# Modulation pieces of two row tiles by 512 columns, twelve of them in a place of their own, and two activation buffers in the projection stage of a hybrid decoder layer

## The chip, the cores and the metric

The kernel runs on the 8 cores of one Trainium2 chip. Every core runs the same program on its own inputs, and no core waits for another. The metric is the device time of the slowest core in microseconds, as the median of several executions. Each core has TensorE (matmuls), VectorE, ScalarE, GpSimd and SyncE, which here only issues DMAs, and 16 DMA engines that serve the queues of all of them.

## The reference

One layer of a decoder with adaptive layer norm: a vector c gives six modulation vectors, and both sub-layers are normalised, scaled and shifted by them.

```python
mod = jnp.einsum('bd,de->be', jax.nn.silu(c), w_ada) + b_ada          # 1024 -> 6 * 1024
sh_m, sc_m, gt_m, sh_f, sc_f, gt_f = [m[:, None, :] for m in jnp.split(mod, 6, axis=-1)]
h = _rmsnorm(x, g_pre_mix) * (1.0 + sc_m) + sh_m
z = jnp.einsum('btd,de->bte', h, w_in)
q, k, v, xr, gr = jnp.split(z, SPLITS, axis=-1)
...
x = x + gt_m * _rmsnorm(mix, g_post_mix)
h = _rmsnorm(x, g_pre_ffn) * (1.0 + sc_f) + sh_f
gate, up = jnp.split(jnp.einsum('btd,df->btf', h, w_ffn_in), 2, axis=-1)
f = jnp.einsum('btf,fd->btd', jax.nn.silu(gate) * up, w_ffn_out)
x = x + gt_f * _rmsnorm(f, g_post_ffn)
```

Between the two pieces lie differential attention over q, k and v and a gated linear recurrence (a width-4 convolution, two gates, a scan) over xr and gr. There are 2048 prompt tokens of width 1024 and 8 decode samples, one for each core. A core owns 256 prompt tokens and one sample, but projects k, v and xr for all tokens up to its own, padded to 2048.

## The kernel before

The program has three stages in a row: `projection`, `attention`, `channel_mixing`. The change lies in `projection`. Its products run in float32r with weight and activation each split into a high and a low part, so a product of 128 x 128 by 256 columns takes three matmuls.

**Groups and tiles.** The tokens come in 8 groups g of 256 (NG). For a group TensorE computes ten output tiles in the order of TILES: x0 to x3 (the recurrence's input), k0 to k3, v0 and v1; group 7 has also g and q tiles. An x or k tile takes 24 matmuls (`tile`, L371), and three PSUM banks take turns, so a tile waits until ScalarE has read the one three before it (`evac`, L502).

**What a group's activations go through.** SyncE loads x(g) into the one buffer `x` (L246) once VectorE has split group g-1. GpSimd sums the squares (L308), TensorE sums over partitions (`norm`, L352), ScalarE takes the root, VectorE the reciprocal and the product (`normalise`, L692), ScalarE modulates in eight steps (`modulate`, L490) and rounds (`round_h`, L495), VectorE takes the low part (`split_h`, L708, which counts `h_split`). All this for group g+1 happens while TensorE works on group g; `norm(g+1)` stands in TensorE's order after k2 of group 0, after k0 of group 1 and after x2 of the later ones (L87), and the tiles behind it wait for it. In the groups 0 and 1 VectorE normalises after `conv(g)`, later before it.

**Modulation.** The 1024 x 6144 matrix w_ada comes in 48 pieces of 128 x 1024 values (0.5 MB). Four pieces make a quad of 512 outputs. A piece is all eight row tiles of 128 by 128 columns. `modulation_piece` (L92) multiplies it with c, a matmul for each row tile, which go to four column groups of the array by turns (`32 * j`); ScalarE copies the quad's row (`read_rows`), TensorE turns it into columns and sums the four groups (`modulation_cols`), VectorE adds the bias (`read_cols`). Quads 0 to 3 (shift and scale of the first norm) are needed before the first tile; quads 4 to 9 run one in each of the groups 0 to 5, after k3 (QUAD_IN). The last two are loaded in `channel_mixing`, with the same function.

**Weights.** Twelve pieces of w_in (w0 to w11) are rounded by ScalarE (`round_w`, L456) and split by GpSimd (w1 to w3) or VectorE (`split_w`); they stay for all groups. Another eight come in group 7.

**The ring.** w_ada and w_in pieces share four slots `raw` (RR). RAW (L52) is the order of the loads; `load(n)` (L234) waits until piece n-4 has been used. The order in every queue is written out by hand and each engine executes its own in order. SyncE: piece 0, x(0), ada 1 to 3, w0, ada 4 to 15, w1 to w4, x(1), w5 to w11, and then a quad and an x for each group. ScalarE after its own small loads: rows(0), round w0, exponentials, rows(1), the root, rows(2), four tiles of modulation, the first half's rounding, rows(3), round w1 and w2, two tiles, the second half's rounding, round w3. VectorE: columns(0), split w0, the constants from its small loads, normalise(0), columns(1), and on. Tile 0 starts with the first half of h (`h0_split`) and waits for the second half (`h_split`) in its middle (L386).

Of the kernel before, what the change touches and what calls it, by code (L numbers as in the profile page):

```python
# [18 lines left out]
P = 128  # L19
# [63 lines left out]
def width(g):  # L83
    return W9 if g == LASTG else OWN
# [6 lines left out]

def modulation_piece(pe, c4, to, c, piece):  # L92
# [62 lines left out]
def projection(nc, mods, io):  # L155

    with ExitStack() as ctx:  # L157
# [3 lines left out]
        def buf(name, shape, dt=F32):  # L161
            return ctx.enter_context(nc.sbuf_tensor("a_" + name, shape, dt))
# [3 lines left out]
        raw = mods["raw"]  # L166
        w_v, w_lo = buf("w_v", [P, NW - 2 * LT, PIECE], F32R), buf("w_lo", [P, NW, PIECE], F32R)
# [30 lines left out]

        raw_in = [sem(f"raw_in{i}") for i in range(RR)]
        c_in, ident_in, k_in, x_in = sem("c_in"), sem("ident_in"), sem("consts_in"), sem("x_in")  # L200
        filled, ada_used, row_read, col_done, col_read = (
# [29 lines left out]
        def _(sy):  # L231
# [14 lines left out]
            def load_x(g):  # L246

                sy.wait_ge(h_split, g)
                sy.dma_start(x[:, :, 0:OWN], io["xT"][:, :, g * OWN:(g + 1) * OWN]).then_inc(x_in, 16)
                if g == LASTG:  # L250
                    sy.dma_start(x[:, :, OWN:W9], io["xs"]).then_inc(x_in, 16)
# [12 lines left out]
            for i in range(2 * LT):  # L264
# [24 lines left out]
        def _(pool):  # L289
# [18 lines left out]
            def sum_squares(g):  # L308

                W = width(g)  # L310
                pool.wait_ge(x_in, 16 * (g + 1 + (g == LASTG)))
                for half in range(2):
# [21 lines left out]
        def _(pe):  # L334
            def modulation_quad(n):

                if n >= 2:

                    pe.wait_ge(row_read, n if n >= ADA_FIRST // QUAD else n - 1)
                for c in range(QUAD):  # L340
                    i = QUAD * n + c
                    raw_wait(pe, RAW_AT["ada", i])
                    modulation_piece(pe, c4, prow(n), c, raw[:, RAW_AT["ada", i] % RR, :]).then_inc(ada_used, 1)

# [110 lines left out]
        def _(act):  # L455
# [205 lines left out]
        def _(dve):  # L661
# [46 lines left out]
            def split_h(g):  # L708
                W = width(g)
# [975 lines left out]
def layouts(i):  # L1685
# [17 lines left out]
    for m in range(KT):  # L1703
# [134 lines left out]
```

## Time and profile before

| what | value |
|---|---|
| median of 3 runs | 843.38 us |
| lowest and highest | 838.48 and 843.79 us |
| the profiled execution's own time | 838.48 us |
| its span, first to last instruction, slowest core (5) | 838.5 us |
| spans of the eight cores | 823.7 to 838.5 us |
| TensorE busy | 722.9 us (86%) |
| VectorE, ScalarE, GpSimd busy | 399.5, 402.0, 325.6 us |
| HBM read | 102.03 MB, 134 GB/s over the span |

The rows come from one profiled execution on core 5, in microseconds from the span's start. L numbers are lines of the kernel before. Busy is the time in which an engine executes; matmuls are pipelined, so a busy TensorE is not one at its peak. The granted clock (PEclk) is a share of full speed. SPq and ACTq rows are DMA issues on the queues of SyncE and ScalarE. In square brackets stands how long the engine was idle before the row and what released it.

### The profile page before, as it was taken

What the parts mean: (1) busy time and instruction counts of PE and PEld (TensorE: products, weight loads), DVE (VectorE), ACT (ScalarE), POOL (GpSimd) and SP (SyncE); (2) the same over time, 40 slices, a digit from 0 to 9 for tenths busy, and PEclk for the clock granted to TensorE, in tenths of its full rate; (3) what the DMA queues carried; (4) which work ended last, traced back from release to release, by engine and by line L of the source; (5) the groups of instructions that cost most, each with busy time, mean ns of one, the idle gap of its engine ahead of it and who ended that gap; (6) DMA issues with size and microseconds to landing.
All of it is one profiled execution on the core that took longest, in us unless ns stands there. A gap on an engine that the chain in (4) does not pass through costs nothing. (4 is left out here: it accounts for less than half of the span.)

```text
span 838.5 us, 13102 instructions; the slowest of 8 cores (823.7 to 838.5 us)
## 1 busy us (share of the span) xinstructions
PE 722.9 (86%) x5449; PEld 661.8 (79%) x5449; DVE 399.5 (48%) x530; ACT 402.0 (48%) x656; POOL 325.6 (39%) x175
## 2 busy tenths in 40 slices
PE   1678897969999999998993678799949999999994
PEld 0368797868989898988981456688949999999994
DVE  0435666381828191929470799963471222220003
ACT  0253553625655555563742655555663444444421
POOL 1235012142121304004001485323555888887842
PEclk9999998989999999999996898898988999999998
DMA  7856350505050505015668966064953556655301
GB/s 207 255 170 204 133 171 30 170 14 182 20 183 20 182 27 176 26 39 136 166 63 118 228 160 160 3 200 159 313 231 93 182 178 183 180 167 159 118 2 50
DMA packets 55725, 114.45 MB, mean 136 GB/s; under 512 B 9201, under 2 KB 32497, under 8 KB 54386
## 3 DMA queue, kind: packets, MB, share of 16 engines
q1 hardware_dynamic: 44898, 101.80, 42.3%
q10 hardware_dynamic: 10128, 9.72, 4.0%
q0 software_dynamic: 640, 2.10, 0.8%
q8 instruction: 43, 0.70, 0.4%
q14 instruction: 16, 0.13, 0.1%
HBM read 102.03 MB, written 10.52 MB: 134 GB/s over the span
## 5 line engine op out<-in xcount | busy, mean ns | idle before, releaser
L1421 PE MATMUL c_tile<-sb_h_hi,sb_w_hi 128*128 128x258 f32 x416 | 121.3, 291 | 8.0 <-DVE sb_h_lo L1655 7.5
L1421 PE MATMUL c_tile<-sb_h_lo,sb_w_hi 128*128 128x258 f32 x416 | 119.1, 286 | 0.0
L314 POOL TENSOR_TENSOR a_sq<-sb_x 128x1024 f32<-128x1024 f32 (+1 forms) x16 | 31.5, 1971 | 220.8 <-DMA sb_x<-xT 189.5
L1354 POOL TENSOR_TENSOR sb_w_o_lo<-sb_raw,sb_w_hi 128x1024 fp32r<-128x1024 f32 (+1 forms) x34 | 80.7, 2383 | 33.3 <-ACT sb_w_hi L1514 33.2
L403 PE MATMUL a_proj<-a_h_hi,sb_w_hi 128*128 128x256 f32 (+1 forms) x320 | 93.3, 292 | 0.0
L403 PE MATMUL a_proj<-a_h_hi,a_w_lo 128*128 128x256 f32 (+1 forms) x320 | 91.7, 287 | 0.0
L403 PE MATMUL a_proj<-a_h_lo,sb_w_hi 128*128 128x256 f32 (+1 forms) x320 | 91.7, 286 | 0.0
L1354 POOL TENSOR_TENSOR c_w_lo<-c_raw,sb_w_hi 128x1024 fp32r<-128x1024 f32 (+1 forms) x33 | 78.5, 2394 | 24.6 <-ACT sb_w_hi L1514 24.6
L1421 PEld LDWEIGHTS c_tile<-sb_h_hi,sb_w_hi 128*128 128x128 f32 x416 | 79.9, 192 | 9.5 <-DVE sb_h_lo L1655 7.6
L403 PE MATMUL a_proj<-sb_h_hi,sb_w_hi 128*128 128x256 f32 x256 | 77.4, 302 | 8.5 <-DVE sb_h_lo L780 3.8
L1421 PEld LDWEIGHTS c_tile<-sb_h_lo,sb_w_hi 128*128 128x128 f32 x416 | 80.4, 193 | 0.2
L403 PE MATMUL a_proj<-sb_h_hi,a_w_lo 128*128 128x256 f32 x256 | 76.1, 297 | 0.0
L403 PE MATMUL a_proj<-sb_h_lo,sb_w_hi 128*128 128x256 f32 x256 | 75.7, 296 | 0.0
L1421 PE MATMUL c_tile<-sb_h_hi,sb_w_o_lo 128*128 128x258 f32 x224 | 64.4, 287 | 0.0
L403 PEld LDWEIGHTS a_proj<-a_h_lo,sb_w_hi 128*128 128x128 f32 x320 | 62.3, 195 | 0.4
L403 PEld LDWEIGHTS a_proj<-a_h_hi,sb_w_hi 128*128 128x128 f32 x320 | 62.0, 194 | 0.7 <-ACT a_gr L518 0.2
L403 PEld LDWEIGHTS a_proj<-a_h_hi,a_w_lo 128*128 128x128 f32 x320 | 62.1, 194 | 0.0
L403 PEld LDWEIGHTS a_proj<-sb_h_hi,sb_w_hi 128*128 128x128 f32 x256 | 52.5, 205 | 9.6 <-DVE sb_h_lo L780 4.1
L151 POOL TENSOR_TENSOR sb_w_hi<-sb_raw,sb_w_hi 64x2048 fp32r<-64x2048 f32 x6 | 27.6, 4617 | 83.4 <-POOLq L157 66.4
L1675 DVE TENSOR_TENSOR c_ft<-c_sg,c_tile 128x258 f32<-128x258 f32 x22 | 9.3, 424 | 98.8 <-PE c_tile L1421 98.8
L1421 PE MATMUL c_tile<-sb_h_hi,c_w_lo 128*128 128x258 f32 x192 | 54.2, 282 | 0.0
L403 PEld LDWEIGHTS a_proj<-sb_h_lo,sb_w_hi 128*128 128x128 f32 x256 | 52.6, 206 | 0.3
(273 smaller groups left out, 1933.4 us busy)
## 6 DMA issues: line engine op xcount, KB each, us to landing
sb_raw<-w_ada SPq DMA_DIRECT2D x40, 512.0 KB, 9.5
sb_raw<-w_in SPq DMA_DIRECT2D x20, 512.0 KB, 7.7
sb_x<-xT SPq DMA_DIRECT2D x9, 1024.0 KB, 10.5
sb_raw<-kz SPq DMA_DIRECT2D x16, 512.0 KB, 9.2
sb_raw<-w_gate SPq DMA_DIRECT2D x12, 512.0 KB, 4.0
sb_raw<-w_up SPq DMA_DIRECT2D x12, 512.0 KB, 4.3
c_raw<-w_gate SPq DMA_DIRECT2D x10, 512.0 KB, 4.0
c_raw<-w_up SPq DMA_DIRECT2D x10, 512.0 KB, 4.8
```

The costliest lines, as they stand in the source:

```text
L151: e.tensor_tensor(k_st[DH:P, c, :], kraw[DH:P, c, :], k_st[DH:P, c, :].bitcast(F32), ALU.subtract).then_inc(mods["k_split"], 1)
L314: link(pool.tensor_tensor(sq[:, :, 0:W], xh, xh, ALU.mult))
L403: mm = pe.matmul(o, a, b, start=k == t == 0, stop=k == KT - 1 and t == 2)
L1354: return e.tensor_tensor(w_lo(n)[:, 0:size(n)], raw(n), w_hi(n)[:, 0:size(n)].bitcast(F32), ALU.subtract)
L1421: mm = pe.matmul(to[:, 0:W9], a[:, f], b[:, k, :], start=first and k == ks[0] and t == 0, stop=last and k == ks[-1] and t == 2)
L1675: dve.tensor_tensor(ft[:, f % 2, :], sg[:, f % 2, :], B[t % CB][:, 0:W9], ALU.mult).then_inc(gated, 1)
```

## The change

- w_ada is laid out anew: a piece is now two row tiles of 128 by the quad's 512 columns. `modulation_piece` takes piece i of a quad and issues two matmuls of 512 columns for row tiles 2i and 2i+1, to column groups 0 and 1 or 2 and 3. Before it issued eight of 128 columns.
- The pieces 4 to 15 (quads 1 to 3) go to a buffer `ada_early` of twelve pieces, without waiting for slots. It lies where `w_lo`, the low parts of w0 to w11, is kept later, so `split_w(i)` waits until piece 4+i has been used (`ada_used`). Each of the three quads has one semaphore, and TensorE waits for all four pieces of it. w0 to w3 take the ring's slots next after the first quad.
- There are two activation buffers x by turns; `load_x(g)` waits for the split of group g-2 instead of g-1. x(0) is asked for before the twelve pieces, x(1) after w4, x(2) after w11, and x(g+3) in group g.
- The quads 4 to 9 run in the groups 1 to 6 instead of 0 to 5.
- The SBUF set aside for software descriptors falls to 4096 bytes a partition.

```diff
-RAW = [("ada", i) for i in range(QUAD)] + [("w", 0)]
-RAW += [("ada", i) for i in range(QUAD, ADA_FIRST)] + [("w", i) for i in range(1, NW)]
+RAW = [("ada", i) for i in range(QUAD)] + [("w", i) for i in range(NW)]
...
-QUAD_IN = {g: ADA_FIRST // QUAD + g for g in range((ADA_LAST - ADA_FIRST) // QUAD)}
+QUAD_IN = {g + 1: ADA_FIRST // QUAD + g for g in range((ADA_LAST - ADA_FIRST) // QUAD)}
...
-    piece = piece.rearrange("p (k f) -> p k f", k=KT)
+def modulation_piece(pe, c4, to, i, piece):
+
+    piece = piece.rearrange("p (k f) -> p k f", k=2)
     for half in range(2):
-        for j in range(4):
-            mm = pe.matmul(to[32 * j:32 * j + 32, c * P:(c + 1) * P], c4[:, 4 * half + j, :],
-                           piece[:, 4 * half + j, :], start=half == 0, stop=half == 1)
+        k = 2 * i + half
+        j = k % QUAD
+        mm = pe.matmul(to[32 * j:32 * j + 32, :], c4[:, k, :], piece[:, half, :], start=k < QUAD, stop=k >= QUAD)
...
-        x, sq = mods["x"], buf("sq", [P, KT // 2, W9])
+        xs2, sq = [buf("x0", [P, KT, W9]), mods["x"]], buf("sq", [P, KT // 2, W9])
...
-                sy.wait_ge(h_split, g)
-                sy.dma_start(x[:, :, 0:OWN], io["xT"][:, :, g * OWN:(g + 1) * OWN]).then_inc(x_in, 16)
+                if g >= 2:
+                    sy.wait_ge(h_split, g - 1)
+                x = xs2[g % 2]
+                sy.dma_start(x[:, :, 0:OWN], io["xT"][:, :, g * OWN:(g + 1) * OWN]).then_inc(x_in[g % 2], 16)
...
-            load(0)
-            sy.dma_start(x[:, :, 0:OWN], io["xT"][:, :, 0:OWN]).then_inc(x_in, 16)
-            for n in range(1, ADA_FIRST + NW):
+            for n in range(RAW_AT["w", 0]):
+                load(n)
+            load_x(0)
+            for i in range(QUAD, ADA_FIRST):
+                sy.dma_start(ada_early[:, i - QUAD, :], io["w_ada"][i]).then_inc(ada_in[i // QUAD], 16)
+            for n in range(RAW_AT["w", 0], NW + QUAD):
                 load(n)
                 if n == RAW_AT["w", 4]:
                     load_x(1)
+            load_x(2)
...
-                if g + 2 < NG:
-                    load_x(g + 2)
+                if g + 3 < NG:
+                    load_x(g + 3)
...
             def split_w(i):
                 dve.wait_ge(w_rounded, i + 1)
+                if i < NW:
+                    dve.wait_ge(ada_used, QUAD + i + 1)
...
+                if 1 <= n < ADA_FIRST // QUAD:
+                    pe.wait_ge(ada_in[n], 16 * QUAD)
...
-    nc = _bacc.Bacc("TRN2", target_bir_lowering=False, num_devices=1)
+    nc = _bacc.Bacc("TRN2", target_bir_lowering=False, num_devices=1, dynamic_dma_scratch_size=4096)
```

The orders of ScalarE and VectorE stay as they were. SyncE's order at the start and over the first groups, before (`sb_raw` is the ring, `sb_x` and `a_x` the activation buffers):

```order
L232 DMA sb_ct<-cT 128x16
L243 DMA sb_raw<-w_ada 128x1024
L253 DMA sb_x<-xT 128x8x256
L243 DMA sb_raw<-w_ada 128x1024 x3
L243 DMA sb_raw<-w_in 128x1024
L243 DMA sb_raw<-w_ada 128x1024 x12
L243 DMA sb_raw<-w_in 128x1024 x4
L249 DMA sb_x<-xT 128x8x256
L243 DMA sb_raw<-w_in 128x1024 x7
L243 DMA sb_raw<-w_ada 128x1024 x4
L249 DMA sb_x<-xT 128x8x256
```

And now:

```order
L235 DMA sb_ct<-cT 128x16
L246 DMA sb_raw<-w_ada 128x1024 x4
L254 DMA a_x<-xT 128x8x256
L261 DMA a_ada_early<-w_ada 128x1024 x12
L246 DMA sb_raw<-w_in 128x1024 x5
L254 DMA sb_x<-xT 128x8x256
L246 DMA sb_raw<-w_in 128x1024 x7
L254 DMA a_x<-xT 128x8x256
L254 DMA sb_x<-xT 128x8x256
L246 DMA sb_raw<-w_ada 128x1024 x4
L254 DMA a_x<-xT 128x8x256
```

The first load of w_in stands behind sixteen pieces of w_ada instead of four, and three loads of x stand ahead of the first quad that runs beside the groups. TensorE's order up to the first tile, before:

```order
L97 MATMUL a_prow<-sb_raw,a_c 32x128 x32
L105 MATMUL a_pcol<-sb_col_pick,a_rows 128x2 x4
L97 MATMUL a_gate<-sb_raw,a_c 32x128 x32
L356 MATMUL a_norm<-a_ssum,sb_ones 128x256
L97 MATMUL a_prow<-sb_raw,a_c 32x128 x32
L105 MATMUL a_pcol<-sb_col_pick,a_rows 128x2 x8
L97 MATMUL a_gate<-sb_raw,a_c 32x128 x32
```

And now:

```order
L97 MATMUL a_prow<-sb_raw,a_c 32x512 x8
L104 MATMUL a_pcol<-sb_col_pick,a_rows 128x2 x4
L97 MATMUL a_gate<-a_ada_early,a_c 32x512 x8
L374 MATMUL a_norm<-a_ssum,sb_ones 128x256
L97 MATMUL a_prow<-a_ada_early,a_c 32x512 x8
L104 MATMUL a_pcol<-sb_col_pick,a_rows 128x2 x8
L97 MATMUL a_gate<-a_ada_early,a_c 32x512 x8
```

Nothing changes its place here; a quad is 8 matmuls of 512 columns instead of 32 of 128.

## Rows read from the trace of the kernel before

**Rows 1.** Busy time, granted clock, DMA share and GB/s of seven stretches (us, then engines)

```profile
0.00:18.00 18.00, 1.08 (x16) 0.66 (x16) 0.35 (x2) 1.50 (x2) 1.14 (x10) 1.00 0.83 213
22.00:31.50 9.50, 6.09 (x76) 4.09 (x78) 3.96 (x14) 2.52 (x5) 4.21 (x4) 1.00 0.74 238
31.50:45.00 13.50, 9.47 (x96) 6.42 (x96) 5.88 (x14) 5.06 (x9) 0.00 (x0) 1.00 0.98 289
114.40:163.00 48.60, 43.39 (x333) 40.16 (x332) 28.25 (x32) 22.40 (x40) 8.39 (x7) 0.93 0.38 114
163.00:213.80 50.80, 42.98 (x332) 39.73 (x332) 27.32 (x32) 22.58 (x40) 19.05 (x14) 0.93 0.31 109
213.80:254.60 40.80, 40.80 (x332) 37.88 (x332) 21.75 (x32) 22.55 (x40) 8.48 (x7) 1.00 0.31 104
336.40:374.40 38.00, 38.00 (x260) 35.40 (x259) 22.05 (x34) 21.88 (x40) 0.00 (x0) 1.00 0.08 29
```

**Rows 2.** Who waited for whom, 60 to 200 us: total, times, longest

```profile
PE a_norm L356 <- POOL a_ssum L323: 13.0, 2, 7.8
```

**Rows 3.** Timeline of GpSimd: start, us, what, idle before and its releaser

```profile
122.11 1.89 POOL L314 TENSOR_TENSOR a_sq<-sb_x 128x1024 f32<-128x1024 f32 x1 [37.07 <-DMA sb_x<-xT]
```

**Rows 4.** Timeline of ScalarE, 55 to 360 us

```profile
73.13 1.06 ACT L462 ACTIVATE sb_w_hi<-sb_raw 128x1024 fp32r<-128x1024 f32 x1 [10.31 <-DMA sb_raw<-w_in]
...
114.44 0.48 ACT L509 ACTIVATE a_xr<-a_proj,sb_valid 128x256 f32<-128x256 f32 x1 [0.58 <-PE a_proj L403]
...
147.60 0.47 ACT L547 ACTIVATE a_ti<-a_gate,a_lv 128x256 f32<-128x256 f32 x1
```

**Rows 5.** Timeline of all engines, 0 to 75 us

```profile
23.54 1.05 ACT L462 ACTIVATE sb_w_hi<-sb_raw 128x1024 fp32r<-128x1024 f32 x1
...
29.07 0.23 DVE L787 TENSOR_TENSOR a_ee<-a_ee 128x64 f32<-128x64 f32 x1 [1.54 <-DMA a_pages<-page_table]
...
30.50 0.20 ACT L568 ACTIVATE a_lsum<-a_lsum 128x2 f32<-128x2 f32 x1 [5.92 <-DVE a_sp L790]
...
32.61 0.60 ACT L476 ACTIVATE a_rows<-a_gate 128x512 f32<-128x512 f32 x1 [0.20 <-PE a_gate L97]
33.78 1.28 ACT L483 ACT_TABLE_LOAD   x1 [0.57 <-PE a_norm L356]
...
37.43 2.29 DVE L696 TENSOR_TENSOR sb_x<-sb_x,a_rstd 128x2048 f32<-128x2048 f32 x1
...
43.13 0.17 DVE L684 TENSOR_TENSOR sb_mod<-a_pcol,sb_bada 128x8 f32<-128x8 f32 x1 [3.41 <-PE a_pcol L105]
...
45.64 3.64 PE L97 MATMUL a_gate<-sb_raw,a_c 128*32 128x128 f32 x64
...
52.53 8.09 POOL L298 TENSOR_TENSOR a_w_lo<-sb_raw,sb_w_hi 128x1024 fp32r<-128x1024 f32 x3 [26.08 <-ACT sb_w_hi L462]
...
58.44 0.58 PE L403 MATMUL a_proj<-sb_h_hi,sb_w_hi 128*128 128x256 f32 x1 [3.81 <-DVE sb_h_lo L780]
```

**Rows 6.** DMA queue q10 (issued by ScalarE), 0 to 60 us: packets, MB

```profile
q10 hardware_dynamic: 1584, 0.79, 5.5%
```

**Rows 7.** Timeline of VectorE, 50 to 200 us

```profile
62.93 1.23 DVE L670 TENSOR_TENSOR a_w_lo<-sb_raw,sb_w_hi 128x1024 fp32r<-128x1024 f32 x1 [4.54 <-ACT sb_w_hi L462]
74.22 6.40 DVE L670 TENSOR_TENSOR a_w_lo<-sb_raw,sb_w_hi 128x1024 fp32r<-128x1024 f32 x3 [10.07 <-ACT sb_w_hi L462]
...
88.08 1.38 DVE L721 TENSOR_SCALAR a_u<-a_xr,a_lv 128x256 f32<-128x256 f32 x4
89.49 5.09 DVE L724 SCALAR_TENSOR_TENSOR a_u<-a_xr,a_lv,a_u 128x256 f32<-128x256 f32 x12
...
124.06 5.48 DVE L721 TENSOR_SCALAR a_u<-a_xr,a_lv 128x256 f32<-128x256 f32 x4
...
137.36 2.29 DVE L696 TENSOR_TENSOR sb_x<-sb_x,a_rstd 128x2048 f32<-128x2048 f32 x1
```

**Rows 8.** Timeline of TensorE, one modulation quad of a steady group

```profile
234.10 1.95 PE L97 MATMUL a_prow<-sb_raw,a_c 128*32 128x128 f32 x64
```

More of the change, by code:

```diff
@@ L166, in projection @@
         raw = mods["raw"]
-        w_v, w_lo = buf("w_v", [P, NW - 2 * LT, PIECE], F32R), buf("w_lo", [P, NW, PIECE], F32R)
+        w_v = buf("w_v", [P, NW - 2 * LT, PIECE], F32R)
+        with nc.sbuf_tensor("a_ada_early", [P, ADA_FIRST - QUAD, PIECE], F32) as ada_early:
+            pass
+        w_lo = buf("w_lo", [P, NW, PIECE], F32R)
         h_hi = [mods["h_hi"], buf("h_hi1", [P, KT, W9], F32R)]
         h_lo = [mods["h_lo"], buf("h_lo1", [P, KT, W9], F32R)]
-        x, sq = mods["x"], buf("sq", [P, KT // 2, W9])
+        xs2, sq = [buf("x0", [P, KT, W9]), mods["x"]], buf("sq", [P, KT // 2, W9])
         ssum, rstd = buf("ssum", [P, W9]), buf("rstd", [P, W9])
@@ L197, in prow @@
             return gps[1] if n < ADA_FIRST // QUAD and n % 2 else prow0
-        raw_in = [sem(f"raw_in{i}") for i in range(RR)]
-        c_in, ident_in, k_in, x_in = sem("c_in"), sem("ident_in"), sem("consts_in"), sem("x_in")
+        raw_in, x_in = [sem(f"raw_in{i}") for i in range(RR)], [sem(f"x_in{i}") for i in range(2)]
+        ada_in = [sem(f"ada_in{i}") for i in range(ADA_FIRST // QUAD)]
+        c_in, ident_in, k_in = sem("c_in"), sem("ident_in"), sem("consts_in")
         filled, ada_used, row_read, col_done, col_read = (
@@ L296, in split_w @@
                 pool.wait_ge(w_rounded, i + 1)
+                if i < NW:
+                    pool.wait_ge(ada_used, QUAD + i + 1)
                 s = i % NW
@@ L310, in sum_squares @@
                 W = width(g)
-                pool.wait_ge(x_in, 16 * (g + 1 + (g == LASTG)))
+                x = xs2[g % 2]
+                pool.wait_ge(x_in[g % 2], 16 * (g // 2 + 1 + (g == LASTG)))
                 for half in range(2):
@@ L339, in modulation_quad @@
                     pe.wait_ge(row_read, n if n >= ADA_FIRST // QUAD else n - 1)
+                if 1 <= n < ADA_FIRST // QUAD:
+                    pe.wait_ge(ada_in[n], 16 * QUAD)
                 for c in range(QUAD):
                     i = QUAD * n + c
-                    raw_wait(pe, RAW_AT["ada", i])
-                    modulation_piece(pe, c4, prow(n), c, raw[:, RAW_AT["ada", i] % RR, :]).then_inc(ada_used, 1)
+                    if ("ada", i) in RAW_AT:
+                        raw_wait(pe, RAW_AT["ada", i])
+                        piece = raw[:, RAW_AT["ada", i] % RR, :]
+                    else:
+                        piece = ada_early[:, i - QUAD, :]
+                    modulation_piece(pe, c4, prow(n), c, piece).then_inc(ada_used, 1)
             def modulation_cols(n):
@@ L484, in root, with modulate_tile @@
                                ).then_inc(rooted, 1)
-            def modulate_tile(k):
+            def modulate_tile(k, g=0):
+                x = xs2[g % 2]
                 act.activation(x[:, k, 0:OWN], x[:, k, 0:OWN], ACT.Identity, scale=mods["mul_m"][:, k, 0:1],
@@ L492, in modulate @@
                 for k in range(KT):
-                    modulate_tile(k)
+                    modulate_tile(k, g)
             def round_h(g):
@@ L499, in round_h @@
                     act.wait_ge(tile_done, max(n for n, t in enumerate(TILES) if t[0] == g - 2) + 1)
-                act.activation(h_hi[g % 2][:, :, 0:width(g)], x[:, :, 0:width(g)], ACT.Copy).then_inc(h_rounded, 1)
+                act.activation(h_hi[g % 2][:, :, 0:width(g)], xs2[g % 2][:, :, 0:width(g)], ACT.Copy).then_inc(h_rounded, 1)
             def evac(n):
@@ L582, in _ @@
             act.wait_ge(modded, QUAD)
-            act.activation(h_hi[0][:, 0:4, 0:OWN], x[:, 0:4, 0:OWN], ACT.Copy).then_inc(h0_rounded, 1)
+            act.activation(h_hi[0][:, 0:4, 0:OWN], xs2[0][:, 0:4, 0:OWN], ACT.Copy).then_inc(h0_rounded, 1)
             read_rows(3)
@@ L591, in _ @@
             act.wait_ge(mod_dve, 1)
-            act.activation(h_hi[0][:, 4:8, 0:OWN], x[:, 4:8, 0:OWN], ACT.Copy).then_inc(h_rounded, 1)
+            act.activation(h_hi[0][:, 4:8, 0:OWN], xs2[0][:, 4:8, 0:OWN], ACT.Copy).then_inc(h_rounded, 1)
             round_w(3)
@@ L692, in normalise @@
             def normalise(g):
-                W = width(g)
+                W, x = width(g), xs2[g % 2]
                 dve.wait_ge(rooted, g + 1)
@@ L708, in split_h @@
             def split_h(g):
-                W = width(g)
+                W, x = width(g), xs2[g % 2]
                 dve.wait_ge(h_rounded, g + 1)
```

11 lines of the change are left out of this document (6 added, 5 removed).

## The prediction

> **What bounds the kernel now.** I read the table of stretches first. Once it runs freely, a group of the projection (256 tokens, ten tiles) takes 40.8 us, and TensorE is busy for all of it. Groups 1 and 2 take 48.6 and 50.8 us with 43.39 and 42.98 us busy, and a group without a modulation quad takes 38.0 us [rows 1]. So TensorE bounds the stage from group 3 on, and something else bounds groups 0 to 2 and the start. The list of waits names it for groups 1 and 2: the norm matmul waits 13.0 us in two waits for GpSimd's sums of squares [rows 2]. GpSimd cannot start them earlier: the single activation buffer is asked for only when the group before is split, and GpSimd stood 37.07 us until x(2) was there, at 122.11 us [rows 3]. In group 0, ScalarE stands 10.31 us for a weight piece that queues behind x(1) [rows 4]. The start is read last, as a timeline: TensorE's modulation matmuls follow the DMA pieces, the second half of tile 0 starts at 58.44 us [rows 5] (I call this time H), and group 1's first tile is read out at 114.44 us [rows 4]. Attention and channel mixing follow in order, so a microsecond saved or lost here moves the end by one.
>
> **The start.** The change puts x(0) and twelve modulation pieces in SyncE's queue ahead of w(0), the first projection weight, which had only four pieces and x(0) before it. But ScalarE still rounds w(0) right after rows(0), ahead of everything else in its order, and VectorE splits it there. Both engines then stand until w(0) lands, and behind them waits the whole chain to H: VectorE's constants, the exponentials, rows(1), the root, normalise(0), the columns, quad 3.
>
> When w(0) lands: 16 pieces of 0.524 MB, x(0) of 1.049 and w(0) make 9.96 MB, and ScalarE's own queue adds 0.79 [rows 6], in all 10.75 MB. By 18 us 18 x 213 = 3.83 MB have come, with the 16 DMA engines 0.83 busy; at 0.98 busy they bring 289 GB/s [rows 1]. The other 6.92 MB take 23.9 us, so w(0) lands at 42.0 us instead of about 23.5 [rows 5]. Bounds: at 238/0.74 = 322 GB/s it is 39.5 us, at 213/0.83 = 257 GB/s 45.0 us [rows 1]. I take 289, the rate of the stretch most like it.
>
> The chain after it, from rows 5 unless said otherwise: rounding 1.05, split 1.23 [rows 7], hand-overs 0.25; constants until the exponentials start, 30.50 - 29.07 = 1.43; exponentials and rows(1) until 33.21, 2.71; the root's table load to the end of normalise(0), 39.72 - 33.78 = 5.94; the reading of quad 1's columns to the end of quad 3, 49.28 - 43.13 = 6.15; quad 3 to H, 58.44 - 49.28 = 9.16. Sum 27.9 us, so H is at 69.9 instead of 58.4: **11.5 us lost** (9.0 to 14.5). The twelve pieces' own place hides nothing of it, because they are not what is late.
>
> In the timeline w(0) is rounded, at 23.54, after the pieces asked for before it were used [rows 5]. By the Trainium skill's page "DMA: Bandwidth & Descriptors", section "Queues, rings and completion order", each DMA engine consumes a ring's descriptors in ring order. That speaks against this change: w(0) cannot overtake.
>
> The new form of the pieces (8 matmuls of 512 columns for 32 of 128 in a quad) streams the same columns. 64 records took 1.95 us in a steady group [rows 8] and 3.64 us at the start [rows 5]. I put the new form at the same time; bounds: 0.3 us less per quad (16 records, fewer to issue), and twice the time if the overlap is halved (a rival below). The added waits on ada_used ahead of the splits are met earlier by quads 1 to 3; w(0)'s needs quad 1, whose bytes lie ahead of w(0). The smaller scratch serves GpSimd's gathers in attention alone; no row shows it short, and I price it at 0, bounds 0 and 2 us.
>
> **Group 0.** w(0) to w(4) and x(1) are in by H, so only w(5) to w(11) follow the splits. GpSimd's three splits took 8.09 us [rows 5], 2.7 each. They start some 2.5 us after quad 3 and free slots at H - 4.6, H - 1.9 and H + 1.4. With an estimated 4.5 us to land, w(5) is there by H and w(7) by H + 6; w(8) to w(11), freed by VectorE's splits beside GpSimd (2.1 us each: three in 6.40 [rows 7]), by H + 11 to H + 17. ScalarE rounds the last at H + 18, VectorE splits it by H + 20, and conv(0), 1.38 + 5.09 us [rows 7], is done at H + 27 with tile reads and GpSimd's sums beside it. Before, conv(0) ended at 94.58 [rows 7] and group 1's first tile was read at 114.44, 19.9 later. So group 0 spans H to H + 46.9 where it spanned 56.0: **9.1 us gained** (8 to 11). What is late next there is the convolution.
>
> **Group 1.** x(2) is now asked for in group 0, and the norm waits for nothing. What is late next is VectorE. conv(1) started at 124.06 and cannot start much sooner, since it needs the group's fourth tile, and x(3)'s sums now fall beside it as x(2)'s did. Its first four operations took 5.48 us there, 1.38 alone; normalise(2) ended at 139.65, 25.2 us after the group's first read [rows 4, 7]. I now put it at 22.9 (19.6 with no contention, 24.5 with all of it), and the reading of the second gate 7.5 later at 30.4, against 148.07 - 114.44 = 33.6 before [rows 4]: **3.2 us gained** (1.5 to 6.4).
>
> **Group 2.** The stall and the slow matmuls behind it go: 50.8 - 40.8 = 10.0 at most; the granted clock in groups 1 and 2 is 0.93 against 1.00 without a stall [rows 1]. But x(4)'s sums run beside scan and normalise; I take 1.5 off: **8.5 gained** (6 to 10). Groups 3 to 5 get 5 to 7 us of such sums each beside scan and normalise. ScalarE's slack there I estimate at 3 us, so 0.5 each: **1.5 lost** (0 to 4).
> The trace shows VectorE operations stretched by 1.7 to 4 times beside GpSimd [rows 7]. The Trainium skill, "SBUF — State Buffer", section "SBUF: two separate sides", says that the shared port pair is an exclusive lock and that the loser blocks for the whole instruction; by that rule alone all of the sums' time would add to VectorE's, and groups 3 to 5 would lose some 4 us each.
>
> **Group 6** gets a quad (the one that group 0 loses is counted there): 40.8 - 38.0 = **2.8 us lost** [rows 1].
>
> **Sum:** -11.5 + 9.1 + 3.2 + 8.5 - 1.5 - 2.8 = 5.0 us faster. The profiled execution has span 838.5 and time 838.48, the lowest of three runs; their median is 843.38. Against its own time that gives 833.5, and against the median **838.4 us**.
>
> **Rivals.**
> 1. *w(0) comes early*, or ScalarE is not stopped by it. For it: DMAs overlap in flight. Against: the order of the landings. H is then set by the last piece: landed near 41, quad 3 over at 45.0, H at 54.2, so 4.2 gained instead of 11.5 lost: 838.4 - 15.7 = 822.7 us.
> 2. *The double buffer gives all it can*, with no contention: -11.5 + 11 + 6.4 + 10 - 2.8 = 13.1, so 830.3 us. For it: the steady groups' full TensorE [rows 1]. Against: GpSimd's new place beside VectorE.
> 3. *Contention eats the gain* in groups 0 to 5: -11.5 + 8 + 1.5 + 6 - 4 - 2.8 = -2.8, so 846.2 us. For it: rows 7.
> 4. *The quads lose their overlap* (the slower side). A piece now holds two column groups instead of four. If two, not four, stream at once, quad 3 costs 3.6 us more at the start and each of the six later quads 1.95 more, all on TensorE where it has no slack: 15.3 us, 853.7 us. It makes the kernel slower than before from a quad of 2.6 us on. Against: the order of the column groups over a quad is as before.
>
> **Chances.** Forecast 0.40, rival 1 0.12, rival 2 0.20, rival 3 0.18, rival 4 0.10. A measurement here tells about 1% (8.4 us) from no change. Faster by over 1% (below 834.9): rivals 1 and 2, 0.32. Slower by over 1% (above 851.8): rival 4, and 0.06 of rival 3 with the first term at its late bound, 0.16. Within 1%: 0.52. The range leaves out most of rival 1 and rival 4: 826 to 851.
>
> **What would show it.** Right: ScalarE's wait ahead of its first rounding of a weight ends at 39 to 45 us; H at 67 to 73; group 1's first tile read 45 to 48 us after H; no norm wait on GpSimd over 1 us in groups 1 and 2; conv(1) and the scans stretched beside GpSimd; a steady quad in 1.6 to 2.0 us. Wrong: w(0) rounded before 35 us, a quad over 3 us, group 1 or 2 at 48 us or more, or groups 3 to 5 over 43 us.

## The result: slower, and where the time went

The changed kernel takes 861.97 us (median of 4 runs, 859.08 to 892.31), the kernel before 841.34 us (median of 4, 838.48 to 843.79) on the same chip. The ratio is 1.0226, with a 95% interval of 1.0183 to 1.0269. The forecast was 838.4 us, 5.0 us faster, with a range of 826 to 851: wrong in sign and outside its range.

Some executions show a lower clock on one die and take longer; the ratios, and the runs called comparable below, leave them out. Where a kernel has a ratio, it is against the kernel before on the same chip. Stage times are means over the eight cores of a profiled execution.

The slowest core of the changed kernel is core 4, with a span of 858.1 us (its execution took 859.97). H is again the time at which the second half of tile 0 starts, and a group is measured from one group's first tile read to the next. A plus is time gained:

| Part | Forecast | Slowest cores (5 before, 4 after) | Mean of eight cores, before and after |
|---|---|---|---|
| start, H | -11.5 | 58.4 to 75.8: -17.4 | 57.6 to 75.1: -17.5 |
| group 0 | +9.1 | 56.0 to 55.0: +1.0 | 55.2 to 55.5: -0.3 |
| group 1 | +3.2 | 48.6 to 50.4: -1.8 | 47.2 to 49.9: -2.7 |
| group 2 | +8.5 | 50.8 to 44.6: +6.2 | 48.7 to 42.2: +6.5 |
| groups 3 to 5 | -1.5 | 122.6 to 122.4: +0.2 | no change |
| group 6 | -2.8 | 38.0 to 40.9: -2.9 | 38.0 to 40.9: -2.9 |
| all that follows | 0 | 464.1 to 469.0: -4.9 | 462.1 to 464.1: -2.0 |

The same in the windows of core 4, laid at the landing of w(0), H and the first reads of groups 1, 2 and 3, and of groups 6 and 7 (columns as in [rows 1]):

```profile
18.00:36.00 18.00, 0.92 (x5) 0.84 (x4) 0.17 (x1) 0.00 (x0) 5.71 (x5) 0.50 0.90 283
36.00:42.00 6.00, 5.22 (x22) 1.32 (x26) 0.00 (x0) 0.00 (x0) 2.61 (x3) 0.50 1.01 336
42.00:49.00 7.00, 3.21 (x16) 0.45 (x8) 0.00 (x0) 0.00 (x0) 0.00 (x0) 0.74 0.33 117
75.80:130.80 55.00, 44.07 (x273) 40.35 (x274) 34.45 (x29) 27.39 (x46) 23.76 (x15) 0.87 0.35 99
130.80:181.20 50.40, 42.92 (x284) 37.88 (x283) 28.14 (x32) 22.34 (x40) 8.60 (x7) 0.93 0.37 105
181.20:225.80 44.60, 42.62 (x284) 37.97 (x284) 27.52 (x32) 22.53 (x41) 14.33 (x9) 0.96 0.39 126
225.80:266.50 40.70, 40.70 (x284) 36.59 (x283) 23.76 (x32) 22.52 (x40) 11.07 (x7) 1.00 0.34 104
348.20:389.10 40.90, 40.90 (x284) 36.77 (x283) 22.19 (x35) 22.51 (x41) 0.00 (x0) 1.00 0.24 78
```

**The start.** The timeline of core 4, SyncE's rows first, then GpSimd, TensorE, ScalarE and VectorE:

```profile
3.07 0.65 SPq L254 DMA_DIRECT2D a_x<-xT  x1
3.76 29.06 SPq L261 DMA_DIRECT2D a_ada_early<-w_ada  x12
32.86 18.92 SPq L246 DMA_DIRECT2D sb_raw<-w_in  x5
...
29.98 1.89 POOL L326 TENSOR_TENSOR a_sq<-a_x 128x1024 f32<-128x1024 f32 x1 [28.67 <-DMA a_x<-xT]
...
36.18 3.64 PE L97 MATMUL a_gate<-a_ada_early,a_c 128*32 128x512 f32 x16 [17.25 <-DMA a_ada_early<-w_ada]
...
49.11 1.06 ACT L480 ACTIVATE sb_w_hi<-sb_raw 128x1024 fp32r<-128x1024 f32 x1 [32.16 <-DMA sb_raw<-w_in]
50.20 1.23 DVE L691 TENSOR_TENSOR a_w_lo<-sb_raw,sb_w_hi 128x1024 fp32r<-128x1024 f32 x1 [31.07 <-ACT sb_w_hi L480]
```

ScalarE stands 32.16 us for w(0), and VectorE 31.07 us behind it. The chain behind w(0) is 26.7 us long, 49.1 to 75.8 (forecast 27.9), so the loss is the landing. The twelve issues took SyncE 29.06 us, so w(0) itself was asked for only at 32.86. x(0) was asked for at 3.07 us and was there at 29.98, where it had been at 17.64 on core 5 before:

```profile
17.64 1.89 POOL L314 TENSOR_TENSOR a_sq<-sb_x 128x1024 f32<-128x1024 f32 x1 [16.33 <-DMA sb_x<-xT]
```

TensorE had little to do meanwhile, and its granted clock stood at 0.50 (1.2 GHz) from 18 to 42 us. [rows 1] show 1.00 for the start of the kernel before, but that trace has no clock event before 64.45 us, and its durations speak for the low level there too. The norm's two matmuls, before, then now at the start and in group 3:

```profile
32.47 1.22 PE L356 MATMUL a_norm<-a_ssum,sb_ones 128*128 128x256 f32 x2
```

```profile
39.75 1.22 PE L374 MATMUL a_norm<-a_ssum,sb_ones 128*128 128x256 f32 x2
...
231.29 0.60 PE L374 MATMUL a_norm<-a_ssum,sb_ones 128*128 128x256 f32 x2
```

At 1.00, in group 3, they take 0.60 us, and 1.22 in both starts. A quad took 3.64 us in both starts, and in a steady group 1.92 us in the new form and 1.95 in the old [rows 5, 8]. So no row shows that the low clock is a new loss.

**Group 0.** VectorE, then GpSimd, core 4:

```profile
95.25 1.23 DVE L691 TENSOR_TENSOR a_w_lo<-sb_raw,a_w_v 128x1024 fp32r<-128x1024 f32 x1 [1.52 <-ACT a_w_v L480]
96.39 1.38 DVE L742 TENSOR_SCALAR a_u<-a_xr,a_lv 128x256 f32<-128x256 f32 x4
97.81 11.36 DVE L745 SCALAR_TENSOR_TENSOR a_u<-a_xr,a_lv,a_u 128x256 f32<-128x256 f32 x12
...
139.90 4.40 DVE L742 TENSOR_SCALAR a_u<-a_xr,a_lv 128x256 f32<-128x256 f32 x4 [1.17 <-ACT a_xr L528]
144.33 8.57 DVE L745 SCALAR_TENSOR_TENSOR a_u<-a_xr,a_lv,a_u 128x256 f32<-128x256 f32 x12
...
154.80 2.29 DVE L717 TENSOR_TENSOR a_x<-a_x,a_rstd 128x2048 f32<-128x2048 f32 x1
```

```profile
98.33 2.12 POOL L326 TENSOR_TENSOR a_sq<-a_x 128x1024 f32<-128x1024 f32 x1 [7.20 <-DMA a_x<-xT]
...
106.92 0.79 POOL L335 TENSOR_TENSOR a_ssum<-a_ssum,a_sq 128x256 f32<-128x256 f32 x1
...
140.14 1.92 POOL L326 TENSOR_TENSOR a_sq<-sb_x 128x1024 f32<-128x1024 f32 x1 [32.43 <-DMA sb_x<-xT]
...
148.41 0.80 POOL L335 TENSOR_TENSOR a_ssum<-a_ssum,a_sq 128x256 f32<-128x256 f32 x1
```

(The lines from 139.90 us on are group 1.) The last weight was split by H + 20.7, as forecast (H + 20). Then the second part of conv(0) took 11.36 us where it had taken 5.09 [rows 7]: the sums of x(2), which the second buffer makes possible this early, run exactly beside it. The gates' matmuls waited for it. The waits of 60 to 200 us have a new row, and the norm's wait for GpSimd [rows 2] is gone:

```profile
PE a_gate L386 <- DVE a_u L745: 9.5, 1, 9.5
```

In group 1 conv(1) takes 12.97 us beside the sums of x(3), where it takes 6.47 alone.

### The profile page after: what moved, and what is told of

It is laid out like the page before. It is cut to its first block and busy times, and to the rows that moved or that the text cites. A ratio compares the mean times of both kernels' runs of the same rounds, so it can differ in the third digit from the quotient of the medians.

```text
span 858.1 us, 11960 instructions; the slowest of 8 cores (840.1 to 858.1 us)
## 1 busy us (share of the span) xinstructions
PE 714.0 (83%) x4873; PEld 635.8 (74%) x4873; DVE 410.4 (48%) x530; ACT 401.7 (47%) x656; POOL 332.3 (39%) x175
## 5 line engine op out<-in xcount | busy, mean ns | idle before, releaser
L421 PE MATMUL a_proj<-sb_h_hi,sb_w_hi 128*128 128x256 f32 x256 | 74.2, 290 | 6.0 <-DVE sb_h_lo L801 6.0
L421 PE MATMUL a_proj<-sb_h_hi,a_w_lo 128*128 128x256 f32 x256 | 73.2, 286 | 0.0
L421 PE MATMUL a_proj<-sb_h_lo,sb_w_hi 128*128 128x256 f32 x256 | 72.9, 285 | 0.0
L309 POOL TENSOR_TENSOR a_w_lo<-sb_raw,sb_w_hi 128x1024 fp32r<-128x1024 f32 x7 | 16.9, 2436 | 106.7 <-ACT sb_w_hi L480 106.7
L386 PE MATMUL a_gate<-a_u,a_wg 128*128 128x256 f32 (+1 forms) x128 | 36.9, 413 | 23.7 <-DVE a_u L745 11.5
L1442 PE MATMUL c_tile<-sb_h_hi,c_w_lo 128*128 128x258 f32 x192 | 54.2, 282 | 0.0
L421 PEld LDWEIGHTS a_proj<-sb_h_hi,sb_w_hi 128*128 128x128 f32 x256 | 49.3, 193 | 6.5 <-DVE sb_h_lo L801 6.3
## 6 DMA issues: line engine op xcount, KB each, us to landing
sb_x<-xT SPq DMA_DIRECT2D x5, 1024.0 KB, 11.5
```

Source lines behind the costliest of these rows:

```text
L386: pe.matmul(gps[n % 2][:, 0:W], wg[:, LT * (i % 2) + i // 2, :], u[:, i // 2, 0:W], start=True, stop=True).then_inc(gate_mm, 1)
L421: mm = pe.matmul(o, a, b, start=k == t == 0, stop=k == KT - 1 and t == 2)
L1442: mm = pe.matmul(to[:, 0:W9], a[:, f], b[:, k, :], start=first and k == ks[0] and t == 0, stop=last and k == ks[-1] and t == 2)
```

## Experiments

The table gives what the stages did (us, mean of eight cores; of "second buffer alone" cores 0 to 3). "w(0) rounded" is when ScalarE starts on it.

| Kernel | w(0) rounded | H | group 0 | group 1 | group 2 | group 3 begins | ratio to before, 95% interval |
|---|---|---|---|---|---|---|---|
| before | 23.2 | 57.6 | 55.2 | 47.2 | 48.7 | 208.7 | 1 |
| changed | 48.2 | 75.1 | 55.5 | 49.9 | 42.2 | 222.7 | 1.0226, 1.0183 to 1.0269 |
| w(0) handled later | 48.9 | 59.6 | 55.7 | 49.7 | 42.4 | 207.5 | 1.0027, 0.9989 to 1.0064 |
| sums behind conv | 49.0 | 76.0 | 48.0 | 42.1 | 40.9 | 207.0 | one run, 843.2 us (before 842.8) |
| both edits | 49.8 | 61.0 | 48.6 | 42.1 | 40.9 | 192.6 | 0.9801, 0.9693 to 0.9909 |
| both, second time | 50.1 | 61.5 | 48.3 | 42.1 | 40.9 | 192.7 | 0.9826, 0.9775 to 0.9876 |
| w(0) asked earlier, sums behind conv | 37.8 | 64.3 | 48.7 | 42.1 | 40.9 | 195.9 | 0.9928, 0.9893 to 0.9962 |
| one buffer | 48.1 | 75.1 | 55.2 | 46.9 | 49.1 | 226.3 | one run, 858.5 us (842.8) |
| two quads under way | 47.5 | 74.5 | 55.7 | 49.5 | 42.1 | 221.7 | two runs, 853.6 and 855.8 us (837.2) |
| x(0) gate | 45.3 | 72.2 | 55.9 | 49.7 | 42.3 | 220.1 | one run, 865.0 us (two of before, 833.4 and 843.5) |
| new form alone | 23.4 | 56.7 | 52.6 | 46.7 | 49.2 | 205.2 | 1.0043, 1.0000 to 1.0087 |
| second buffer alone | 23.3 | 57.2 | 58.2 | 49.2 | 43.0 | 207.6 | one run, 834.4 us (842.8) |
| buffer, sums behind conv | 24.2 | 57.9 | 55.9 | 42.1 | 40.9 | 196.9 | 0.9896, 0.9743 to 1.0049 |
| the same, x(2) asked later | 24.9 | 59.4 | 49.2 | 42.1 | 40.9 | 191.6 | 0.9802, 0.9753 to 0.9851 |

In brackets stands the median of the kernel before on that chip.

**1. w(0) handled later.** The changed kernel, with two calls moved.

```diff
             read_rows(0)
-            round_w(0)
...
+            round_w(0)
             read_rows(3)
...
             read_cols(0)
-            split_w(0)
...
             split_h0(0, h0_rounded, h0_split)
+            split_w(0)
             read_cols(3)
```

> The changed kernel, with ScalarE's rounding of w(0) moved from behind the first quad's rows to just before the last quad's rows, and VectorE's part of w(0) moved behind the first split of h. Theory A (the start is late because the three engines stand 29 to 32 us for w(0), which lands at 48 to 49 us, while the third quad is whole at 41.3 to 41.6): they go on with the quads as these land, H comes at 60 to 65 us instead of 72 to 77, the later stages keep their lengths, and the run takes 846 to 852 us. Rival B (the transfers of the whole early queue are late, w(0) is only one of them): H at 71 us or later, 858 us or more.

H came at 59.6 us, 15.5 earlier, though w(0) landed only 1.0 us sooner (mean 47.1 us for 48.1). ScalarE on core 4:

```profile
37.00 0.60 ACT L494 ACTIVATE a_rows<-a_gate 128x512 f32<-128x512 f32 x1 [2.97 <-PE a_gate L97]
...
48.36 1.04 ACT L480 ACTIVATE sb_w_hi<-sb_raw 128x1024 fp32r<-128x1024 f32 x1
```

The rounding of w(0) has no wait ahead of it, and everything else was done before. The median of all its runs is 848.52 us; the comparable ones lie from 841.1 to 848.6, with 844.1 in their middle, below the forecast 846 to 852. Theory A holds in its cause, and was a little too small.

**2. GpSimd's sums behind the convolution.**

```diff
+                if g >= 2:
+                    pool.wait_ge(conved, g - 1)
                 pool.wait_ge(x_in[g % 2], 16 * (g // 2 + 1 + (g == LASTG)))
```

> The changed kernel, with GpSimd's sums of squares of x(g), g from 2 on, held until VectorE has made convolution g - 1. Theory A (VectorE's convolutions in groups 0 and 1 are slow because GpSimd works beside them: 11.36 us for the twelve-operation part of conv(0), 5.09 in the kernel before): that part takes 5 to 6.5 us, group 0 falls from 55.0 us (core 4) to 48 to 50, group 1 from 50.5 to 46 to 48, and the run takes 850 to 854 us. Rival B (the sums are then late themselves, and the normalising of x(g) waits for them): the part is short, but the groups keep their lengths, 860 us or more. Rival C (VectorE is slow there for another reason): the part stays above 10 us, 860 to 864.

VectorE and GpSimd on core 4, conv(0) and what follows:

```profile
100.45 1.38 DVE L744 TENSOR_SCALAR a_u<-a_xr,a_lv 128x256 f32<-128x256 f32 x4
101.87 5.09 DVE L747 SCALAR_TENSOR_TENSOR a_u<-a_xr,a_lv,a_u 128x256 f32<-128x256 f32 x12
...
107.08 1.75 DVE L718 RECIPROCAL a_rstd<-a_rstd 128x256 f32<-128x256 f32 x1
108.86 2.29 DVE L719 TENSOR_TENSOR sb_x<-sb_x,a_rstd 128x2048 f32<-128x2048 f32 x1
```

```profile
107.09 1.89 POOL L328 TENSOR_TENSOR a_sq<-a_x 128x1024 f32<-128x1024 f32 x1 [12.72 <-DVE a_u L747]
109.06 3.24 POOL L329 TENSOR_TENSOR a_sq<-a_sq 128x512 f32<-128x512 f32 x1
```

The twelve operations are back at 5.09 us. Conv(0) ends at H + 28 (core 4), where the forecast had H + 27. Groups 0 to 2 give back 7.5, 7.8 and 1.3 us, more than expected in group 1. The one comparable run is 843.2 us, 18.8 below the changed kernel's median. Theory A holds, and was too small.

**3. Both.** The two diffs together.

> The changed kernel with both edits: w(0) rounded later, and GpSimd's sums behind the convolutions. Theory (the two losses add up): H at 56 to 63 us as with the first edit alone, groups 0, 1 and 2 at 46 to 50, 42 and 41 us as with the second, run 826 to 832 us. Rival (once h(0) is early, w(0) to w(7), which land at 50 us and later, set group 0): group 0 at 53 us or more, 834 us or more.

> The pair of edits once more (w(0) rounded later, sums behind the convolutions), on the chip of these runs, to place it against the kernel before more narrowly. If 0.980 was real: ratio to the kernel before 0.977 to 0.986, 822 to 830 us. If it was the luck of the earlier call: 0.99 or more.

The savings add: group 3 begins 30.1 us earlier than in the changed kernel, where the single edits gave 15.2 and 15.7. The medians of all runs are 826.42 and 831.83 us; the second lies above its range of 822 to 830, its ratio inside. The second was on another chip, where the kernel before had a median of 847.12 us over all runs; the ratios agree. This kernel beats both the changed kernel and the one before.

**4. w(0) asked for earlier.** The order of SyncE, with the sums held back as in 2:

```diff
             for i in range(QUAD, ADA_FIRST):
+                if i == 2 * QUAD:
+                    load(RAW_AT["w", 0])
                 sy.dma_start(ada_early[:, i - QUAD, :], io["w_ada"][i]).then_inc(ada_in[i // QUAD], 16)
-            for n in range(RAW_AT["w", 0], NW + QUAD):
+            for n in range(RAW_AT["w", 1], NW + QUAD):
```

> The changed kernel with GpSimd's sums behind the convolutions, and with w(0) asked for behind the second quad instead of behind the fourth; ScalarE and VectorE keep the changed kernel's order. Theory A (what comes last out of the early queue is late, whatever it is: while the DMA share falls from 0.7 to 0.1 between 40 and 50 us, a few of the 16 engines still carry their part of it): w(0) is rounded by 36 to 41 us, the fourth quad now lands last, at 48 to 50, and H comes at 62 to 67 us; with groups 0 to 2 at 46 to 50, 42 and 41 us the run takes 829 to 836 us. Rival B (w(0) has a late landing of its own, from its layout or because its place in the ring comes free late): rounded at 45 us or later, H at 72 us or more, run 840 us or more.

w(0) was rounded at 35.6 to 41.5 us and H came at 61.9 to 68.5, so its place decides, as theory A has it. Eight pieces fewer ahead of it, 4.19 MB or 14.5 us at 289 GB/s, brought it forward by 10.4 us only. The fourth quad was whole at 46.0 to 53.1 us (mean 49.4, from the events of its semaphore), after w(0) now, as theory A has it. The median, 838.41 us, lies above the range; on this chip the comparable runs of the kernel before were at 844.8.

**5. One buffer.** `xs2` names one buffer twice, and x(g) is asked for when h(g-1) is split.

> The changed kernel with a single activation buffer, as the kernel before has it: x(g) is asked for when h(g - 1) is split, pieces, places and order otherwise as changed. Theory A (the buffer gives 8 us in group 2 and 3 us in group 6 and costs 4 to 6 us by contention in groups 0 and 1): group 2 is again at 50 to 51 us, group 0 at 50 to 56, H stays at 72 to 77 us, and the run takes 864 to 872 us. Rival B (the buffer's contention costs as much as it gives): 858 to 863 us, groups 0 and 1 then 6 us or more below those of the changed kernel. The start cannot get back to 58 us unless x(2) in the early queue is what keeps w(0) back, and x(2) is not in it in either.

Neither fits. Group 2 lost 6.9 us and group 1 won 3.0. Its comparable run is 0.6 us under the lowest of the changed kernel, its group 3 begins 3.6 us later: without experiment 2, the second buffer was worth 3.6 us there, and nothing that the one run could show. Conv(0) took 5.09 us here (core 4), but with x(1) asked for only at H, ScalarE stood 8.97 us for a weight behind it, and group 0 was as long.

**6. At most two quads under way, and 7. the x(0) gate.** Waits of SyncE in the early queue:

```diff
                 if i == 2 * QUAD:
-                    for j in range(QUAD):
-                        raw_wait(sy, j)
+                    sy.wait_ge(x_in[0], 16)
                 if i == 3 * QUAD:
                     sy.wait_ge(ada_in[1], 16 * QUAD)
                 sy.dma_start(ada_early[:, i - QUAD, :], io["w_ada"][i]).then_inc(ada_in[i // QUAD], 16)
             sy.wait_ge(ada_in[2], 16 * QUAD)
```

(minus: kernel 6 alone; plus: kernel 7 alone; the other lines stand in both.)

> The changed kernel, with at most two quads of modulation pieces under way at once: SyncE asks for the third quad when the first has landed, for the fourth when the second has, for w(0) when the third has. Theory A (with some twenty transfers in the queue together, later ones take bytes beside earlier ones, so x(0) came at 30 us and w(0) at 48 though its bytes were due by 42): x(0) lands at 15 to 22 us, the first quad by 28, w(0) at 40 to 45 us, H at 67 to 72, run 855 to 859 us. Rival B (the bytes set it, and each wait adds the 2 us and more that a transfer takes from issue to landing): w(0) at 48 to 54 us, H 75 to 81, run 860 to 868 us.

> The changed kernel, where SyncE asks for the third quad only when x(0) has landed, for the fourth when the second has, for w(0) when the third has, so that at the start only the first quad, x(0) and the second quad are under way together (4.2 MB and x(0)'s 1.05). x(0) was asked for at 3.1 us and landed at 30.0 in the changed kernel (28.3 with two quads under way), 7.5 MB having come by then; in the kernel before, with a ring of a few slots, at 16.7 to 17.6. Theory A (transfers in the queue share the engines, so each one lands late when many are in it): with nine transfers in all x(0) lands at 17 to 24 us, the second quad by 26; w(0) at 45 to 50, since the bytes ahead of it stay and the waits add to them; H 72 to 77 and the run 857 to 865 us. Rival B (x(0) is slow by its own form, eight rows of 1 KB a partition): it lands at 27 us or later.

With two quads under way w(0) came 0.7 us sooner and x(0) at 28.7 us in the mean (29.1 in the changed kernel): theory A is not borne out, nor is B; the two runs lie at and just under the low end of A's range. With the gate x(0) came at 24.7 to 27.3, mean 25.8, and w(0) 2.9 us sooner in spite of the waits, again between the two theories. The kernels whose early queue is the changed one's have means for x(0) from 26.7 to 30.4 us, so only the gate's lies outside what one queue does by itself. The gate also answers another suspect, that w(0) is late because SyncE asks for it late: here it was asked for later and landed sooner. Its issue on core 4 and the time from there to its landing, changed kernel and gate:

```profile
sb_raw<-w_in SPq DMA_DIRECT2D x1, 512.0 KB, 16.2
```

```profile
35.70 10.43 SPq L246 DMA_DIRECT2D sb_raw<-w_in  x5
...
sb_raw<-w_in SPq DMA_DIRECT2D x1, 512.0 KB, 7.7
```

That is 32.86 + 16.2 = 49.1 us, and 35.70 + 7.7 = 43.4. What had come when x(0) landed, read from the windows of a core of each kernel (before, gate, two quads, changed):

```profile
0.00:17.60 17.60, 1.08 (x16) 0.66 (x16) 0.35 (x2) 1.50 (x2) 0.78 (x9) 1.00 0.82 210
```

```profile
0.00:24.70 24.70, 7.90 (x24) 2.55 (x24) 1.16 (x7) 2.10 (x3) 0.78 (x9) 0.80 0.80 227
```

```profile
0.00:28.30 28.30, 7.26 (x24) 1.71 (x24) 1.16 (x7) 2.10 (x3) 0.78 (x9) 0.82 0.86 235
```

```profile
0.00:30.00 30.00, 7.68 (x24) 2.52 (x24) 1.15 (x7) 2.10 (x3) 0.80 (x10) 0.75 0.87 250
```

Time by rate gives 3.7, 5.6, 6.7 and 7.5 MB. Asked for ahead of x(0), itself included, were 1 or 4 pieces, 1.05 MB, and at most 0.79 MB of ScalarE's: 2.4 MB before and 3.9 MB after. So x(0) landed only after 1.3 to 3.6 MB of later transfers had come beside it, the more of them were in flight. The gate kernel's 865.0 us says little on its price: it is a single run, and one of its cores has a mean clock of 0.883.

**8. The new form alone,** in the kernel before.

> The kernel before, with the modulation pieces in their new form (two row tiles by 512 columns, 512-wide products) and nothing else changed: places, order and buffer as before. Theory A (the form is free, since a quad's sixteen records took 3.64 us in either form): H at 58 to 60 us, groups as before, 839 to 844 us, within 0.5 per cent of the kernel before. Rival B (four small products in four quarters of the array went side by side and the wide ones do not): PE's busy time grows by some 1.9 us for each of the eight warm quads and 3.6 for a cold one, 850 us or more.

A quad takes 3.56 us at the start (core 4; 3.64 on core 0) and 1.9 us in a steady group, and the ratio is 1.0043. Group 0 was 2.6 us shorter, which no run explains. Theory A holds: the form is free, and the predicted rival of lost overlap is out.

**9. The second buffer alone, and 10. with the sums behind the convolutions.**

> The kernel before with the second activation buffer alone: modulation pieces, their places and their order stay, x(1) is asked for behind piece 4, x(2) behind piece 11, x(g + 3) in group g. Theory A (the buffer is the good part of the change, the twelve own places the bad one): H stays at 58 to 60 us, group 2 falls from 50.8 to 42 to 45 us, groups 0 and 1 fall by up to 5 us each or stay, and the run takes 826 to 834 us. Rival B (GpSimd's sums run into VectorE's convolutions here as well, and take the gain back): groups 0 and 1 get longer by 3 to 6 us each, 834 to 842 us. Rival C (what was lost behind group 7 in the changed kernel, some 4 us, comes from the second buffer): group 7 and the hand-over to attention are longer, 4 us on top of either.

> The kernel before with the second activation buffer and with GpSimd's sums of x(g), g from 2 on, held until convolution g - 1 is made; no modulation piece is touched. Theory (start, buffer and contention are separate terms that add up): H at 56 to 60 us as before, group 0 at 46 to 50 us, group 1 at 42, group 2 at 41, so that group 3 begins at 185 to 191 us where it began at 213.8 in the kernel before (core 5), and the run takes 814 to 822 us. Rival (with the start of before the first convolutions meet something else, the modulation pieces that land until 60 us for one): group 0 stays at 53 us or more, 824 us or more.

Alone, it shortens group 2 by 5.7 us against all cores of the kernel before, and lengthens groups 0 and 1 by 3.0 and 2.0: rival B's cause, at and under the low end of its 3 to 6 us. Group 3 begins 1.1 us earlier. The one comparable run, 834.4 us, lies where the ranges of A and B meet, and decides nothing. What follows the projection is 464.5 us in the mean of cores 0 to 3, where all cores before have 462.1, less than rival C's 4 more, and no more than one kernel varies there (below). With the sums held back groups 1 and 2 fall to 42.1 and 40.9, but group 0 stays at 55.9, which the rival expected. ScalarE, core 4, shows why:

```profile
95.52 0.38 ACT L524 ACTIVATE sb_kout<-a_proj 128x256 f32<-128x256 f32 x1 [12.93 <-DMA kz<-sb_kout]
```

It has two buffers for k, and waits 12.93 us for a store to leave one of them (8.3 to 12.9 over the cores), while x(2) (asked for at 76.0) and group 0's quad (77.9) are in flight. In the kernel before, without x(2) there, it waited 5.03 us on core 5:

```profile
93.01 0.38 ACT L516 ACTIVATE sb_kout<-a_proj 128x256 f32<-128x256 f32 x1 [5.03 <-DMA kz<-sb_kout]
```

**11. x(2) asked for later.** `load_x(2)` moves behind group 0's quad and waits until convolution 0 is made.

> The kernel before with the second activation buffer and the sums behind the convolutions, where x(2) is asked for behind group 0's quad and only when convolution 0 is made. Theory A (in group 0 of that pair ScalarE's k store stands 8.3 to 12.9 us, because x(2) and a quad are in flight beside it; 4.8 to 5.0 us in the kernel before, 1.3 to 2.1 where no quad follows): its wait falls to 4 to 6 us, group 0 from 53 to 61 us to 48 to 53, groups 1 and 2 stay at 42 and 41, run 822 to 829 us. Rival B (the wait stays, since the quad alone makes it, or x(2) is then too late for group 1): group 0 stays, or group 1 grows to 46 us or more, 830 us or more.

```profile
82.26 0.38 ACT L526 ACTIVATE sb_kout<-a_proj 128x256 f32<-128x256 f32 x1 [4.78 <-DMA kz<-sb_kout]
```

The wait is 4.78 us on that core (4.5 to 6.4 over the cores), group 0 falls by 6.7 us to 49.2, and the run to 827.7 us (median), 0.9802 of the kernel before. Theory A holds. This kernel has no piece of modulation in a place of its own, and is as fast as the pair of edits.

## Why the prediction was wrong

- **"So w(0) lands at 42.0 us"** is the first step that failed. It landed at 45.6 to 50.0, mean 48.1, beyond the late bound of 45.0. The sum divided the bytes asked for ahead of w(0) by the rate. By 42 us 0.90 and 1.01 of the engines' time were in use and some 11.4 MB had come on core 4, more than the 10.75 MB counted; but part of it was asked for behind w(0). The trace has an event for each of the sixteen parts in which a transfer lands. On core 4 twelve parts of w(0) were in by 39.6 us and the last at 49.1; on every core 12 or 13 were in by 42. So the sum fits most parts, and the wait ends with the last. In the last 7 us on core 4 the engines were 0.33 busy. The rule of ring order from the Trainium skill, "DMA: Bandwidth & Descriptors", section "Queues, rings and completion order", was used as if it bounded the landing. The same section says that each pair of queue row and DMA engine is a ring of its own. The trace agrees with rings that are not in step: the parts of w(0) landed 10.4 us apart in the mean. With SyncE's waits (experiments 6 and 7) they landed 2.9 and 2.8 us apart, but the waits took most of that back, and w(0) came 0.7 and 2.9 us sooner. Why some parts lag, no run shows; ScalarE's small loads (0.79 MB) are in flight at the same time, and no experiment moved them.
- **The chain of 27.9 us** from w(0) to H was right (26.9 in the mean), and so was its cause: experiment 1 takes it out and gets 15.5 us back. Rival 1 is that world in its second form, ScalarE not stopped, but its H of 54.2 came at 59.6: it had the last modulation piece near 41 us, and the last quad was whole at 45.8 in the mean.
- **Group 0, "9.1 us gained"**, failed, by 9.4 us in the mean, the largest miss. Its order of landings and splits was right to 1 us. But conv(0) was priced at 1.38 + 5.09 us from a trace in which nothing ran beside it. The forecast even said that it would run "with tile reads and GpSimd's sums beside it", put nothing down for them, and gave no reason; the text on group 1 had the very mechanism. The sums of x(2) were moved out of group 1 and into conv(0). Experiment 2 gives 7.5 us back.
- **Group 1, "3.2 us gained"**, failed for the same reason. The contention was in the argument, but x(2) was to be normalised 22.9 us after the group's first read, at most 24.5, below the 25.2 of the old trace; it took 26.3 (154.80 + 2.29 - 130.8), with 12.97 us for conv(1). Experiment 2 gives 7.8 us back.
- **Group 2** (+8.5) had the right mechanism and was 2.0 to 2.3 us too large. **Groups 3 to 5** lost nothing: GpSimd is busy 11.07 us in group 3 and VectorE's time grew from 21.75 [rows 1] to 23.76, but TensorE stayed busy for all 40.7 us. **Group 6** (-2.8) was right.
- **What follows the projection** was priced at nothing. It is 4.9 us longer on the slowest core and 2.0 in the mean; over the cores it runs from 457.9 to 464.5 before and from 457.0 to 469.0 after. The pair of edits, the same kernel twice, has means of 464.0 and 469.3 us there, so 2.0 us need not come from the change. No experiment isolates it, and it stays open.
- **The rivals.** Rival 3 (846.2) had the right kind of cause and missed the size; rival 4, the only one slower by over 1%, named the wrong cause. A slower rival belonged where the largest lost terms were: w(0) later than its bytes, with the double buffer taken up by contention.

## What to carry to other kernels

Early transfers are not free: whatever is asked for beside a transfer delays it, and an engine whose order has that transfer's consumer first stands for all of it, so move the consumer together with the load. When a buffer lets work start earlier, find what it will run beside; the gain here, at the start of group 3 30 us against the changed kernel and 16 against the one before, was in w(0)'s place in two orders and one wait, not in the twelve places: experiment 11 reaches it without them. Where a stage's price comes from a trace in which it ran alone, ask what the change puts next to it.

## What the runs showed of the hardware

- VectorE's twelve operations of scalar_tensor_tensor (128x256) took 5.09 us alone and 11.36 beside 9.4 us of GpSimd's tensor_tensor, 6.3 us more; the whole of conv(1) took 12.97 for 6.47 beside 9.1 us, 6.5 more. So VectorE lost 0.67 to 0.71 of GpSimd's time here. The Trainium skill, "SBUF — State Buffer", section "SBUF: two separate sides", has an exclusive lock for the whole instruction, by which up to all of it would be lost; the measured share is smaller.
- It isn't always VectorE that pays. In experiment 2 VectorE's multiply of 128x2048 kept its 2.29 us, and GpSimd's 128x512 sum took 3.24 us instead of 1.29: 1.95 us more, of 2.09 us in which the two ran beside each other.
- A transfer of 1.05 MB, x(0), landed at 14.8 to 18.1 us with about five others in flight (asked for at 1.6) and at 25.2 to 32.2 with twelve more behind it (asked for at 3.1 to 3.5). Its sixteen parts do not land together: in the mean of the changed kernel's cores the first came at 15.7 us, the eighth at 17.3 and the last at 29.0.
